# Forget logits between the token blocks in place of values; the second half of the first values inside iteration one

## The edit

The forget tile becomes the second tile of the order instead of the fourth. In place of the first half of the values, TensorE computes the forget logits between the token blocks, in four parts of 256 tokens, in buffer 1 instead of buffer 2. The first half of the values of pairs 0 and 1 is computed after the last keys of pair 0. The second half, `values(1)`, becomes part of iteration one (e = 0), between the scores and the probability transposes, and the keys of pair 1 move behind these transposes, as in iterations two to six. The first query part moves to buffer 0. In the last but one iteration all 31 taps of the last convolution run ahead of the remainder of the last values, where it stood between the halves of the taps; in the last iteration one more tile is split ahead of the first gate sum.

```diff
@@ -96,13 +96,12 @@
...
-T_K, T_V, T_F = [use(at_pair(0, KEY))], [use_group(0, VALUE)], use(W_FORGET)
-T_V.append(T_V[0])
+T_K, T_F, T_V = [use(at_pair(0, KEY))], use(W_FORGET), [use_group(0, VALUE)]
 T_Q, T_B, T_C, T_A = [use_group(0, QUERY)], [], [], []
...
 for e in range(PAIRS - 1):
-    if 1 <= e < PAIRS - 2:
+    if e < PAIRS - 2:
         T_V.append(use_group((e + 1) // 2, VALUE))
@@ -132,7 +131,7 @@
...
 use(W_OC + KD, T_USES - T_O)
-FIRST = [T_K[1]] + T_V[2:PAIRS - 1] + [T_K[PAIRS - 1], T_GC]
+FIRST = T_V[1:PAIRS - 1] + [T_K[PAIRS - 1], T_GC]
@@ -160,7 +159,7 @@
...
-    return n <= T_F
+    return n <= T_V[0] + 1
@@ -308,8 +307,8 @@
...
         rows_set, rows_in = sems("rows_set", "rows_in")
-        q_rows, qb_trans, q_hi, q_lo, k_hi, k_lo, first_values, v_saved, v_hi, v_lo = sems(
-            "q_rows", "qb_trans", "q_hi", "q_lo", "k_hi", "k_lo", "first_values", "v_saved", "v_hi", "v_lo")
+        q_rows, qb_trans, q_hi, q_lo, k_hi, k_lo, v_saved, v_hi, v_lo = sems(
+            "q_rows", "qb_trans", "q_hi", "q_lo", "k_hi", "k_lo", "v_saved", "v_hi", "v_lo")
         s_ready, m_ready, e_ready, r_ready, p_ready, t_done, pt_hi, pt_lo, pv_done, o_hi, o_lo = sems(
@@ -512,7 +511,7 @@
...
-            return bank(psum[1 if p in (1, PAIRS - 1) else 0], 1)
+            return bank(psum[1 if p == PAIRS - 1 else 0], 1)
@@ -586,14 +585,14 @@
...
             splits = Splits(split_lo, pool, by_pool)
-            splits.before(T_F - AHEAD)
+            splits.before(T_V[0] + 1 - AHEAD)
...
-            pool.wait_ge(w_lo_p, POOL_TILES[T_F + 1])
+            pool.wait_ge(w_lo_p, POOL_TILES[T_V[0] + 2])
             pool.memset(kb[:, :].bitcast(F32), 0.0).then_inc(rows_set, 1)
@@ -696,21 +695,19 @@
...
-            def first_value_rows(j):
-                pe.wait_ge(n_lo, j + 1)
-                pe.wait_ge(*split_ready(T_V[0] + 1))
-                return value_rows(0, j)
-
-            def forget_logits():
-
+            def first_forget_logits(i):
+
+                cols = slice(i * 2 * P, (i + 1) * 2 * P)
+                pe.wait_ge(n_lo, 2 * i + 2)
                 pe.wait_ge(*split_ready(T_F))
+                part_of = (h_a, h_b)[i // 2]
+                there = slice(i % 2 * 2 * P, (i % 2 + 1) * 2 * P)
                 for kd in range(KD):
                     both = weights(T_F)[HI][:, kd * P:(kd + 1) * P]
-                    for i, o in enumerate(halves(psum[2])):
-                        for s in (HI, LO):
-                            last = pe.matmul(o, both, window_half(i, kd, s), start=(kd == 0 and s == HI),
-                                             stop=(kd == KD - 1 and s == LO))
-                last.then_inc(f_done, 1)
+                    for s in (HI, LO):
+                        last = pe.matmul(psum[1][:, cols], both, part_of[:, kd, s, there], start=(kd == 0 and s == HI),
+                                         stop=(kd == KD - 1 and s == LO))
+                return last
@@ -722,8 +719,6 @@
...
                     pe.wait_ge(b_rows, FACTORS[e][0] // 2 + 1)
-                if e == 0:
-                    pe.wait_ge(v_lo, 2)
                 if e == PAIRS - 2:
@@ -732,22 +727,24 @@
...
             def keys(e):
+                pe.wait_ge(q_lo, e + 1)
                 if e >= 2:
                     pe.wait_ge(o_lo, 2 * (e - 1))
-                    pe.wait_ge(q_lo, e + 1)
                     pe.wait_ge(y_ready, sum(len(bs) for bs in FACTORS[:e]))
...
-                if s == 2:
-                    pe.wait_ge(q_lo, 2)
+                if s == 0:
+                    pe.wait_ge(f_dve, 1)
+                if s == 1:
+                    pe.wait_ge(v_lo, 1)
                 if s - 2 in ROW_GROUPS:
...
                     pe.wait_ge(v_saved, s)
-                else:
+                elif s:
                     pe.wait_ge(v_lo, values_done(s - 2))
@@ -827,26 +824,20 @@
...
             norm_transpose(2)
-            first_value_rows(0)
+            first_forget_logits(0)
             norm_transpose(3)
-            first_value_rows(1)
             norm_transpose(4)
...
             norm_transpose(5)
-            first_value_rows(2)
+            first_forget_logits(1)
             norm_transpose(6)
-            first_value_rows(3).then_inc(first_values, 1)
+            first_keys(2)
             norm_transpose(7)
-            first_keys(2)
-            pe.wait_ge(n_lo, TB)
-            forget_logits()
-            first_keys(3).then_inc(gemm_done, 1)
-            pe.wait_ge(v_lo, 1)
-            for j in range(TB // 2):
-                last = value_rows(1, j)
-            last.then_inc(gemm_done, 3)
+            first_forget_logits(2)
+            first_forget_logits(3).then_inc(f_done, 1)
+            first_keys(3).then_inc(gemm_done, 2)
+            values(0)
             own_rows(T_Q[0], psum[3][:, 0:GROUP_W])
-            pe.wait_ge(f_dve, 1)
             branch_a(0)
@@ -871,9 +862,7 @@
...
                     query_and_factor_transposes(e)
-                if e == 0:
-                    keys(e + 1)
-                elif e + 2 < PAIRS:
+                if e + 2 < PAIRS:
                     values(e + 1)
@@ -883,7 +872,7 @@
...
                     prob_transposes(e, h)
-                if e and e + 2 < PAIRS:
+                if e + 2 < PAIRS:
                     keys(e + 1)
@@ -897,10 +886,7 @@
...
                 if e in ROW_GROUPS:
-                    if e == 0:
-                        pe.wait_ge(q_lo, 2)
-                    else:
-                        pe.wait_ge(v_lo, values_done(e))
+                    pe.wait_ge(v_lo, values_done(e))
                     g = e // 2 + 1
@@ -1148,15 +1134,12 @@
...
-            act.wait_ge(first_values, 1)
-            odd_saved(0, 0)
-            even_hi(0, 0)
             load_table(ACT.Exp)
...
             act.wait_ge(f_done, 1)
-            act.activation(u_flat[r, :], psum[2][DH:DH + NH, :], ACT.Copy).then_inc(f_act, 1)
+            act.activation(u_flat[r, :], psum[1][DH:DH + NH, :], ACT.Copy).then_inc(f_act, 1)
             act.wait_ge(par_in, 16)
@@ -1191,12 +1174,13 @@
...
             keys_hi(0)
-            splits.before(1)
+            splits.before(T_V[0])
             act.wait_ge(f_dve, 4)
...
             load_table(ACT.Exp)
-            splits.before(T_F + 1)
-            values_out(1)
+            act.wait_ge(gemm_done, T_V[0] + 2)
+            odd_saved(0, 0)
+            even_hi(0, 0)
             rows_out(T_Q[0], row_room(u_acc, 0), psum[3][:, 0:GROUP_W], q_rows)
@@ -1220,7 +1204,7 @@
...
                         even_saved_hi(e // 2)
-                if e in (0, PAIRS - 2):
+                if e + 2 == PAIRS:
                     keys_hi(e + 1)
@@ -1228,7 +1212,7 @@
...
                 if e + 1 < PAIRS:
-                    splits.before(T_K[e + 1] + 1 if e in (0, PAIRS - 2) else T_K[e + 1])
+                    splits.before(T_K[e + 1] + (e + 2 == PAIRS))
                 for h in range(2):
@@ -1444,9 +1428,8 @@
...
             splits.before(0)
-            even_lo(0, 0)
             v.wait_ge(f_act, 1)
-            v.tensor_tensor(u_flat[r, :], psum[2][r, :], u_flat[r, :], ALU.add).then_inc(f_dve, 1)
+            v.tensor_tensor(u_flat[r, :], psum[1][r, :], u_flat[r, :], ALU.add).then_inc(f_dve, 1)
             v.wait_ge(f_act, 2)
@@ -1547,12 +1530,11 @@
...
             keys_lo(0)
-            splits.before(1)
             v.wait_ge(c_hi, 1)
             remainder(v, c_st[:, LO, :], prob[r, 1, :], c_st[:, HI, :], c_lo)
-            splits.before(T_F + 1)
-            even_lo(0, 1)
-            splits.before(T_Q[0] + 2)
+            splits.before(T_V[0])
+            even_lo(0, 0)
+            splits.before(T_Q[0])
             branch_a_c(0)
@@ -1584,28 +1566,28 @@
...
                     convolution(e)
-                    if e in (0, PAIRS - 2):
+                    if e + 2 == PAIRS:
                         keys_lo(e + 1)
...
                 else:
+                    splits.before(T_GC + 2)
                     gate_add(0, psum[0], 1, T_GB + KD)
...
                     remainder(v, pt[:, LO, :, head_cols(h)], by_block(psum[2 + h]), pt[:, HI, :, head_cols(h)], pt_lo)
-                if e and e + 2 < PAIRS:
+                if e + 2 < PAIRS:
                     keys_lo(e + 1)
...
                     v.wait_ge(conv_done, e + 1)
-                    conv_taps(e + 1, range(KC // 2))
+                    conv_taps(e + 1, range(KC))
+                    conv_sum(e + 1)
                     splits.before(T_V[e + 1])
                     even_lo(e // 2, 1)
-                    conv_taps(e + 1, range(KC // 2, KC))
-                    conv_sum(e + 1)
                 if e + 1 == PAIRS:
```

## The program it belongs to

```python
def hybrid_mixer(h, w_in, ...):
    z = jnp.einsum("btd,de->bte", h, w_in)
    (a_b, a_c, a_u, q, k, v, f_logit, c_val, c_gate, g_a, g_b, g_c) = split_columns(z)
    y_a = (a_b * causal_depthwise_conv(a_c * a_u, conv_a)) @ w_out_a
    log_f = jax.nn.log_sigmoid(f_logit + b_forget)          # (tokens, 16 heads)
    c = jnp.cumsum(log_f, axis=1)
    o = softmax(mask(q @ k.T * scale + c_q - c_k)) @ v       # 16 heads of 64
    y_b = o @ w_out_b
    u = causal_depthwise_conv(c_val * jax.nn.sigmoid(c_gate), conv_c) + conv_c_bias   # 31 taps
    y_c = jax.nn.silu(layer_norm(u)) @ w_out_c
    ga, gb, gc = jnp.split(jax.nn.sigmoid([g_a, g_b, g_c] + b_gate), 3)
    return (ga * y_a + gb * y_b + gc * y_c) @ w_o
# x: (1, 1024, 1024) float32; the mixer, then cross-attention to 256 memory tokens, then a SwiGLU
# FFN of width 2816, each behind an RMSNorm and with a residual, and a last RMSNorm
```

## Where the time went without the edit

| | |
|---|---|
| median of 3 runs (lowest, highest) | 625.98 us (624.5, 642.04) |
| profiled execution | 624.7 us |
| its span on the slowest core (of 617.4 to 622.9) | 622.9 us |
| TensorE matmul busy | 590.5 us, 95% |
| VectorE busy | 506.3 us, 81% |
| ScalarE busy | 350.7 us, 56% |
| chain that ended last | PE 81%, DVE 12%, DMA 3%, ACT 2% |
| data moved | 120.61 MB, mean 194 GB/s |

### Profiler output for the unedited kernel

How to read it: one execution, slowest core, us unless ns; L and a number is a source line. 1 busy time by engine, 2 the same in 40 slices (tenths; PEclk the granted TensorE clock), 3 DMA queues, 4 the chain that set the end, 5 groups by cost and what they waited for, 6 DMA issues and landing times.

```text
span 622.9 us, 9359 instructions; the slowest of 8 cores (617.4 to 622.9 us)
## 1 busy us (share of the span) xinstructions
PE 590.5 (95%) x3652; PEld 521.7 (84%) x3652; DVE 506.3 (81%) x788; ACT 350.7 (56%) x451; POOL 34.6 (6%) x62
## 2 busy tenths in 40 slices
PE   8799976999999999999999989899998999999996
PEld 6698965998998998999989878788766987888884
DVE  4454879588798786996887989799999778999995
ACT  5356742353543534534534444778786667887784
POOL 2303110010010010100100100000000000000000
PEclk9799979799999999999999998899999999999999
DMA  9803271361541542505515538899999958999950
GB/s 259 281 11 103 101 214 63 107 238 35 169 171 41 168 167 68 171 1 174 200 52 168 175 148 245 254 330 340 331 339 327 284 183 295 324 339 328 319 185 35
DMA packets 34287, 120.61 MB, mean 194 GB/s; under 512 B 4721, under 2 KB 4881, under 8 KB 34226
## 3 DMA queue, kind: packets, MB, share of 16 engines
q1 hardware_dynamic: 31968, 115.88, 55.7%
q0 software_dynamic: 2128, 3.96, 2.3%
q10 hardware_dynamic: 146, 0.16, 0.1%
HBM read 119.31 MB, written 0.66 MB: 193 GB/s over the span
## 4 chain that ended last, share of the span: by engine, by line
PE 81%; DVE 12%; DMA 3%; ACT 2%; issue 1%; POOL 1%; ACTq 0%; DVEq 0%
PE ps L436 24%; PE ps L690 18%; PE ps L403 13%; PE ps L420 7%; DVE w_lo L381 5%; PE ps L495 4%; PE ps L417 4%; PE ps L818 4%; PE ps L799 2%; DMA row<-rows 1%; PE ps L711 1%; DMA w_raw<-wt 1%; DVE u_acc L1483 1%; DVE u_odd L1483 1%; ACT w_hi L374 1%
## 5 line engine op out<-in xcount | busy, mean ns | idle before, releaser
L381 DVE TENSOR_TENSOR w_lo<-w_raw,w_hi 128x1024 fp32r<-128x1024 f32 x115 | 137.7, 1222 | 12.9 <-ACT w_hi L374 12.4
L374 ACT ACTIVATE w_hi<-w_raw 128x1024 fp32r<-128x1024 f32 x119 | 122.2, 1052 | 39.1 <-PE ps L420 24.8
L420 PE MATMUL ps<-h_b,w_hi 128*128 128x260 f32 (+1 forms) x256 | 64.5, 330 | 5.3 <-DVE pt L505 5.3
L690 PE MATMUL ps<-w_hi,h_b 128*128 128x256 f32 x384 | 69.5, 282 | 0.0
L690 PEld LDWEIGHTS ps<-w_hi,h_b 128*128 128x128 f32 x384 | 59.4, 188 | 0.0
L436 PE MATMUL ps<-w_hi,n_t 128*128 128x512 f32 x176 | 57.7, 399 | 0.0
L690 PE MATMUL ps<-w_lo,h_b 128*128 128x256 f32 x192 | 53.9, 281 | 0.0
L690 PE MATMUL ps<-w_hi,h_a 128*128 128x256 f32 x256 | 49.4, 292 | 4.6 <-POOL w_lo L381 4.6
L420 PEld LDWEIGHTS ps<-h_b,w_hi 128*128 128x128 f32 x256 | 41.0, 199 | 5.8 <-DVE pt L505 5.6
L690 PEld LDWEIGHTS ps<-w_hi,h_a 128*128 128x128 f32 x256 | 41.7, 197 | 4.8 <-issue 4.8
L417 PE MATMUL ps<-h_b,w_lo 128*128 128x130 f32 (+1 forms) x256 | 45.0, 258 | 0.0
(11 more groups left out here) (248 smaller groups left out, 1308.1 us busy)
## 6 DMA issues: line engine op xcount, KB each, us to landing
w_raw<-wt SPq DMA_DIRECT2D x119, 512.0 KB, 5.7
raw_mid<-wt SPq DMA_DIRECT2D x36, 512.0 KB, 10.2
raw_more<-wt SPq DMA_DIRECT2D x28, 512.0 KB, 11.3
raw_early<-wt SPq DMA_DIRECT2D x13, 512.0 KB, 8.9
xin<-x SPq DMA_DIRECT2D x8, 512.0 KB, 11.0
raw_late<-wt SPq DMA_DIRECT2D x7, 512.0 KB, 9.6
raw_last<-wt SPq DMA_DIRECT2D x6, 512.0 KB, 9.0
row<-rows POOLq DMA_DIRECT2D x5, 512.0 KB, 7.8
```

The costliest lines, as they stand in the source:

```text
L374: act.activation(hi, source, ACT.Copy).then_inc(w_hi_done, 1)
L381: eng.tensor_tensor(lo, source, hi.bitcast(F32), ALU.subtract).then_inc(w_lo_p if by_pool(n) else w_lo_v, 1)
L420: last = pe.matmul(both, w[HI][:, block], moving(kd), start=(kd == 0), stop=(kd == KD - 1))
L690: last = pe.matmul(o, x(kd)[a], both_tiles(n, b, kd), start=(kd == 0 and a == b), stop=(kd == KD - 1 and a == LO))
```

## On the chip

New time over old: 0.9771, so faster.

The changed kernel takes 610.9 us (median of 4 runs, 610.7 at the lowest) where the kernel before takes 625.4 us: ratio 0.9771, 95% interval 0.9749 to 0.9794. The mean span goes from 621.0 us (46 cores of seven executions; 620.1 to 621.8 from one to another) to 607.2 us (30 cores of four; 606.2 to 607.8), 13.8 us less.

A forecast was written before the change was run, and what follows sets the result against it. TensorE was taken to bound the kernel almost everywhere, so only its waits and half-clock stretches could be saved: 3 + 8 + 3 = 14 us, from 626 to 612 us, 8 in 10 between 605 and 619.

The forecast's parts named there:

- 3 us at the start: Up to the first scores: two losses of 7.2 us go, a new norm-chain wait comes; gain 2 to 4 us, counted 3.
- 8 us in iteration one: Iteration one: the 5.3 us wait for the remainder of the probabilities and 2.6 us of low clock go; gain 8 us.
- 3 us at the gates: Turn from keys to gates: fifth gate tile ready 2 us earlier, earlier split perhaps 1 us more; gain 3 us.
- the other outcome that the forecast named: Iteration one: thirteen tiles split behind a long value product, load pairs exposed (twice 6.4 us), clock falls; kernel 630 us.
- the wait for the value split: At the start: TensorE's 4.6 us wait for the second value tile's split goes, with the low clock behind it.
- the new wait for the norm chain: At the start: block four normalised at about 25 us, some 2.7 us after the transposes ahead; clock may fall there.
- stays: the same ring of five raw buffers feeds the same tiles: Before the first scores: the wait for the gate sums, fed by a 6.43 us weight load, stays; no gain.
- the split ahead of the gate sum: At the gates: splitting one tile earlier, ahead of the gate sum, may give 1 us more.

## Review

### Why the prediction was right in total, and in which steps it missed

The forecast was 612 us, 14 us less, as a sum of 3 us at the start, 8 us in iteration one and 3 us at the gates. Measured were 610.9 us, and 13.8 us less on the mean span of all executions; on the two profiled ones 12.6 us less, as 0.9, 8.7 and 3.2 us (the first two are medians of the cores). So the start gained 2 us less than forecast and the rest 1 us more.

**The main cause.** The time falls because TensorE waits less and because it runs less at half clock behind its waits. On the mean of the eight cores its idle time fell from 32.6 to 25.3 us, 7.3 us less, and its busy time from 587.6 to 582.2 us, 5.4 us less, for a span that is 12.6 us shorter. The products of TensorE are the same (the forget logits are cut into 64 products of 256 columns where they were 32 of 512), so the 5.4 us are clock. On the slowest core of each, the waits of 0.3 us and more sum to 26.3 us before and 20.4 us after, and the mean granted clock went from 0.976 of 622.9 us to 0.989 of 609.0 us.

**Iteration one (forecast 8, measured 8.7 us).** This step was right. Before, one key product of 11.2 us stood between scores and probability transposes, while VectorE needed softmax, 31 taps of a convolution and remainders; TensorE waited 5.3 us (up to 6.2 us on other cores), and the clock was 0.72 in the 11 us behind it. With the value product there too TensorE is not idle in this iteration on any core, although 13 weight tiles are split in it, so the other outcome that the forecast named, 630 us by weight loads exposed behind the long value product, did not come. With the value product put back ahead of the first scores, and the keys of pair 1 between scores and transposes again, TensorE waited 8.5 us for the same remainder at every core, and the mean span rose by 5.1 us.

**The parts were taken as independent, and they are not.** The forecast gave the early forget logits a gain of their own and the move of the values another. Moving only the values, in the kernel before, made the mean span 2.3 us longer (623.3 against 621.0 us): the value product had covered the chain that follows the forget logits (logarithm, scan, two table loads), from 53.4 to 66.6 us in that run, in which ScalarE splits one weight tile only. TensorE stood still for 7.5 us, and the first scores came only 1.7 us earlier for 11.4 us less work. With the forget logits between the token blocks as well, and the gates as before, the mean span was 612.3 us. So once the values are moved, the early forget logits are worth 11 us (623.3 to 612.3), mainly not by the wait for the value split that they replace, but because the first half of the values now lies on top of their chain and the 7.5 us are gone.

**The start (forecast 3, measured 0.9 us).** The wait for the value split (4.6 us) and the half clock behind it (0.50 for 5.5 us) went, as said, and the new wait for the norm chain (2.8 us) and the clock of 0.67 for 5.1 us behind it were foreseen. The clock column in the kernel before, and then the wait and the clock in the kernel after:

```profile
24.20:29.70 5.50, 5.49 (x26) 5.50 (x27) 0.94 (x1) 0.00 (x0) 0.00 (x0) 0.50 0.89 282
```

```profile
22.10:24.90 2.80, 0.01 (x1) 0.00 (x0) 2.04 (x3) 2.73 (x7) 1.70 (x1) 1.00 1.01 335
24.90:30.00 5.10, 5.07 (x30) 5.07 (x31) 4.60 (x6) 2.46 (x5) 0.00 (x0) 0.67 0.96 347
```

These alone would leave 2.7 us (7.2 gone; 2.8 and 1.7 come). The step that was mis-sized is that nothing else was put down to the early forget logits: the first value product now waits 0.8 us until VectorE has taken them out of their buffer, and their last part waits 0.5 us for block eight where a wait of 0.3 us was before. The mean wait for the gate sum grew by 0.2 us, from 3.7 to 3.9 us. The other 0.6 us or so are not traced to single waits.

The step "stays: the same ring of five raw buffers feeds the same tiles", which gave the wait for the gate sum no change, held on seven of the eight cores (3.2 to 3.9 us, as before). On the slowest core it became 5.9 us, behind a load of 9.13 us; on the others the load at that place took 5.9 to 7.1 us, against 5.6 to 6.7 us in the kernel before. The two value tiles are loaded a second time in just this burst; that this made the one load longer is not shown. What the step had wrong is to take the wait for a limit of the loads. With VectorE computing the gate sum ahead of the remainders of two tiles that it did not need yet, the wait fell to 0.9 to 1.4 us, the clock stayed at 1.00, and the mean span fell by 4.9 us to 602.3 us.

**The gates (forecast 3, measured 3.2 us).** The mechanism was right: the second half of the taps stood between the last values and the splits of the next gate tiles. That the size came out is in part luck. The forecast counted 2 us for one wait and perhaps 1 us for the split ahead of the gate sum, and no clock. In the profile before, TensorE has two waits for these splits, and the clock behind the first (2.0 us) is 0.83 for 10.2 us, 1.7 us of clock for 2.0 us of wait:

```profile
PE ps L436 <- DVE w_lo L381: 3.7, 2, 2.0
```

```profile
372.00:374.00 2.00, 0.03 (x2) 0.01 (x1) 1.97 (x5) 1.22 (x2) 0.00 (x0) 1.00 0.00 0
374.00:384.20 10.20, 10.20 (x49) 8.61 (x49) 10.16 (x9) 4.24 (x4) 0.00 (x0) 0.83 0.78 227
```

On the mean of the eight cores these waits fell from 3.9 to 0.9 us, 3.0 us as counted, but TensorE's idle time in this stage fell by 1.5 us only, as waits for other tiles grew: the one for `z_t` from 0.8 to 1.0 us before to 1.4 to 1.7 us, and one of 0.8 to 1.0 us for `pt` is new on seven cores. The clock gave the other 1.6 us. With this part of the change alone undone, the waits for splits came back at 4.7 us (3.9 to 5.6 us), the clock on one core at 0.90 for 52 us, and the mean span rose by 5.1 us. So undoing it costs more than it gained over the kernel before, 4.8 against 3.2 us in this stage of the profiled executions; why is open.

The granted clock explains why a count of waits is too low: in the 5 us behind the 5.9 us wait it is 0.50 throughout. The Trainium skill, page "TensorE: Matmul & The Clock Gate", Part 1, says that the activity gate of TensorE's clock has two states, 1.2 GHz when idle and 2.4 GHz when busy. The 0.50 and the 1.00 of these stretches agree with it, and by it a mean such as 0.83 is, as an estimate, a third of the stretch at half clock.

What was not run: the early forget logits alone, with the values ahead of the first scores in the order of before, and the two edits at the gates apart.

### What to carry to other kernels

Price a wait of the busiest engine with the stretch behind it: of the 12.6 us gained, 7.3 were idle time and 5.4 clock, and the waits that went had cost between half of their own length and nearly all of it again in low clock (4.6 us and 2.6 us, 5.3 us and 2.6 us, 2.0 us and 1.7 us). Before a long product is moved, list everything that it covers on the other engines and in the loads, at the place that it leaves as well as at the place that it goes to; the same move of 11.4 us lost 2.3 us by itself and gained 8.7 us together with the early forget logits (621.0 to 612.3 us). And when an engine that works in order releases the critical one, look at what stands ahead of the releasing instruction in its queue: a remainder that nobody needed yet held the first scores for 3 to 6 us behind a load.

### What the runs showed of the hardware

A wait of only 2.0 us had a low clock behind it (0.83 for 10.2 us), and one of 2.8 us brought 0.67 for 5.1 us. The length of the wait alone does not set this price: in the changed kernel the 5 us behind the wait for the gate sum ran at 0.50 on core 5, which had waited 3.2 us, and at 0.66 on core 4, which had waited 3.8 us. The time of one 512 KB load varies at one and the same place: the load in the chain there took 5.9 to 7.1 us on seven cores and 9.13 us on the eighth, in a stretch in which the DMA engines of that core were busy for 0.95. The table load of ScalarE took 1.28 us, with the next instruction 0.02 us behind it. The Trainium skill, page "ScalarE: Activation LUTs", section "What ACT_TABLE_LOAD costs", has about 1283 ns for the load, which agrees, and adds a drain of about 1380 ns to each switch; in this trace ScalarE ends an instruction at 48.16 us, loads from 48.18 us and starts the next at 49.48 us, so none is seen, and the measurement decides.
